# Weight products of the second block as three fp32r products of high and low parts

**Trace summary.** The page is one execution under the profiler, slowest core; times in us unless marked ns, Lnnn a source line. Parts: engine busy times, 40 slices in busy tenths (PEclk is TensorE's granted clock), DMA queues, the critical chain, the costliest instruction groups (busy, mean ns, idle before and its releaser), DMA issues.

```text
span 3158.4 us, 30925 instructions
## 1 busy us (share of the span) xinstructions
PE 2366.3 (75%) x9831; PEld 1544.3 (49%) x9831; DVE 1774.7 (56%) x3782; ACT 703.0 (22%) x1328; POOL 1075.7 (34%) x1103
## 2 busy tenths in 40 slices
PE   6998899998979979985455555558998545455555
PEld 3554778996559857754222222225776322222222
DVE  2342656764456623136777777751213677787774
ACT  1141333332323314401011111111430111111111
POOL 2000000000000000005777777760000677777774
PEclk8999899998889989997777877778999777777777
DMA  8351586662225252137999999994213899999997
GB/s 241 107 184 57 202 300 245 183 212 94 80 80 187 107 206 107 54 133 265 387 407 406 384 400 401 409 372 171 107 54 134 315 400 406 406 404 403 405 401 285
DMA packets 263142, 797.55 MB, mean 253 GB/s; under 512 B 20793, under 2 KB 23065, under 8 KB 262976
## 3 DMA queue, kind: packets, MB, share of 16 engines
q0 software_dynamic: 151264, 542.69, 44.7%
q1 hardware_dynamic: 110736, 250.62, 21.9%
q10 hardware_dynamic: 976, 2.22, 0.2%
HBM read 793.60 MB, written 1.84 MB: 252 GB/s over the span
## 4 chain that ended last, share of the span: by engine, by line
PE 65%; POOL 15%; issue 8%; DMA 5%; DVE 5%; ACT 1%; POOLq 1%; DVEq 0%; ACTq 0%; SPq 0%
PE bank L599 25%; PE bank L1046 15%; POOL big L537 10%; PE bank L827 9%; PE bank L844 8%; POOL ring L537 5%; DMA big<-in_expert_u,picks 2%; PE bank L619 1%; PE bank L740 1%; DMA ring<-in_expert_u,picks 1%; DMA ring<-in_w_ff 1%; DVE xn L1354 1%; PE bank L941 1%; PE bank L748 1%; PE bank L632 1%
## 5 line engine op out<-in xcount | busy, mean ns | idle before, releaser
L1046 PE MATMUL bank<-big,hT 128*128 128x512 f32 x1104 | 505.2, 619 | 470.3 <-ACT hT L1316 470.3
L537 POOL DMA_INDIRECT big<-in_expert_u,picks x336 | 338.1, 1006 | 741.5 <-DVE picks L1819 618.5
L1046 PEld LDWEIGHTS bank<-big,hT 128*128 128x128 f32 x1104 | 219.0, 200 | 754.2 <-ACT hT L1316 486.4
L599 PE MATMUL bank<-hT,ring 128*128 128x256 f32 x1792 | 404.0, 384 | 14.2 <-DMA ring<-in_w_in 8.8
L537 POOL DMA_INDIRECT big<-in_expert_v,picks x368 | 370.0, 1006 | 112.2 <-issue 107.0
L599 PEld LDWEIGHTS bank<-hT,ring 128*128 128x128 f32 x1792 | 339.9, 192 | 60.3 <-DMA ring<-in_w_in 9.2
L1597 DVE TENSOR_TENSOR w_lo<-ring,w_hi 128x1024 fp32r<-128x1024 f32 x192 | 233.4, 1222 | 148.1 <-ACT w_hi L1216 146.8
L1046 PE MATMUL bank<-ring,hT 128*128 128x512 f32 x432 | 196.9, 614 | 154.6 <-ACT hT L1316 154.6
L599 PE MATMUL bank<-ring,hT 128*128 128x512 f32 (+1 forms) x736 | 294.1, 560 | 7.7 <-DVE hT L1411 4.6
L1216 ACT ACTIVATE w_hi<-ring 128x1024 fp32r<-128x1024 f32 x192 | 201.5, 1059 | 322.0 <-PE bank L827 132.9
L1832 DVE CUSTOM_DVE_ANT_0 xn<-big,gate 128x1024 f32<-128x1024 f32 x168 | 205.9, 1226 | 58.3 <-DMA big<-in_expert_u,picks 40.5
(11 more groups left out here) (264 smaller groups left out, 3571.1 us busy)
## 6 DMA issues: line engine op xcount, KB each, us to landing
ring<-in_w_ff SPq DMA_DIRECT2D x48, 2048.0 KB, 7.6
ring<-in_w_in SPq DMA_DIRECT2D x26, 2048.0 KB, 8.9
ring<-in_w_mod SPq DMA_DIRECT2D x24, 2048.0 KB, 11.6
ring<-in_w_out SPq DMA_DIRECT2D x8, 2048.0 KB, 7.8
ring<-in_w_query SPq DMA_DIRECT2D x8, 2048.0 KB, 11.4
big<-in_expert_v,picks POOLq DMA_INDIRECT x368, 6.6
big<-in_expert_u,picks POOLq DMA_INDIRECT x336, 6.5
ring<-in_w_diff_o SPq DMA_DIRECT2D x2, 2048.0 KB, 7.6
```

The costliest lines, as they stand in the source:

```text
L537: pool.indirect_dma_start(out=expert[slot_of[g]], out_offset=None, in_=tables[value], in_offset=bass.IndirectOffsetOnAxis(ap=picks[:, t, k ...
L599: last = nc.tensor.matmul(o, lhs[k], rhs[k], start=k == 0, stop=k == n - 1)
L1046: last = nc.tensor.matmul(outs[half][:, :], diag[:, (freed_p[g] - 1) % NP, :], expert[slot_of[g]][:, half * CH:(half + 1) * CH], start=Fal ...
```

**Old kernel.**

| what | value |
|---|---|
| time, median of 3 | 3167.2 us (3163.67 to 3169.32) |
| profiled execution's own time, its span | 3161.11 us, 3158.4 us |
| mean granted clock of TensorE | 0.872 |
| busy: PE, PE weight load, DVE, ACT, POOL | 2366.3, 1544.3, 1774.7, 703.0, 1075.7 us |
| chain that ended last | PE 65%, POOL 15%, issue 8%, DMA 5%, DVE 5% |
| PE of the fp32 helper L599 in that chain | 25% of the span |
| L1597, DVE subtraction of a quarter 128x1024 | x192, mean 1222 ns |
| L1216, ACT copy of a quarter 128x1024 | x192, mean 1059 ns |

**Task.**

```python
h = rms_norm(x, norm1_g[layer])
proj = h @ w_in[layer]                 # 1024 x 5128: columns, and two row chunks (values)
dq, dk, dv, fq, fk, fv, ff, ga, gb = jnp.split(proj, split_points, axis=-1)
y_diff = diff_attention(dq, dk, dv, rel_bias, diff_lambda[layer], lam_init, diff_subln_g[layer])
y_fox = forgetting_attention(fq, fk, fv, ff + b_forget[layer])
merged = sigmoid(ga) * (y_diff @ w_diff_o[layer]) + sigmoid(gb) * (y_fox @ w_fox_o[layer])
x = x + merged @ w_out[layer]
x = x + peer_ffn(rms_norm(x, norm2_g[layer]), w_query[layer], sub_keys[layer],
                 expert_u[layer], expert_v[layer])   # 8 heads x 16 experts of 16384 per token
```

**Modification.** All 18 weight chunks of a layer, split into 72 quarters, are multiplied as three fp32r products; the small matrix `wff` too. The ring's slots 0 and 1 take the raw chunks, slots 2 and 3 hold four high and four low quarters, in the query stage `big` does, so that 8 gather slots of `big` rather than 12 can be filled ahead of the last scores. ACT makes high parts up to four quarters ahead, DVE low parts; activations are split on their way out of PSUM. The norm vector is multiplied in with the row's factor in one operation, and the vectors of norm 1 and of the last norm are loaded ahead of the layer's end.

```diff
-SEARCH_SLOT = (CHUNKS_B - 4) % SLOTS
+RAW = 2
...
+SPLITS = [(c, i, ROWS_OF if c in (2, 5) else COLS) for c in range(10) for i in range(4)]
+MERGE = len(SPLITS)
+SPLITS += [(10 + a, i, PAIR) for i in range(4) for a in range(2)]
+OUT = len(SPLITS)
+SPLITS += [(c, i, ROWS_OF) for c in (12, 13) for i in range(4)]
+QUERY = len(SPLITS)
+SPLITS += [(c, i, COLS) for c in range(14, 18) for i in range(4)]
...
+        h2_hi = over(hT_at, "h2_hi", [P, KD, SEQ], 0)
+        h2_lo = over(hT_at, "h2_lo", [P, KD, SEQ], 2048)
+        m_hi = over(xn_at, "m_hi", [P, KD, SEQ], 0)
+        m_lo = over_big("m_lo", [P, KD, SEQ], 10240)
+        w2_hi = over(ring_at, "w2_hi", [P, 4, D], 2 * KD * CH)
+        w2_lo = over(ring_at, "w2_lo", [P, 4, D], 3 * KD * CH)
+        q_hi = over_big("q_hi", [P, 4, D], 0)
+        q_lo = over_big("q_lo", [P, 4, D], 4096)
+        ff_hi = over(kT_at, "ff_hi", [P, KD, FH], 512)
+        ff_lo = over(kT_at, "ff_lo", [P, KD, FH], 576)
+        qq = x[:, 2:4, :].rearrange("p a (b n) -> p (a b) n", n=SEQ)
...
-        expert = [big[:, (j + 4) % SLOTS_OWN * D:((j + 4) % SLOTS_OWN + 1) * D] for j in range(SLOTS_OWN)]
+        expert = [big[:, (j + 8) % SLOTS_OWN * D:((j + 8) % SLOTS_OWN + 1) * D] for j in range(SLOTS_OWN)]
...
-                    sp.wait_ge(chunk_used, l * CHUNKS_B + CHUNKS_A + max(0, c - SLOTS + 1))
-                    sp.nop(nofuse=True)
-                    if c == 0:
+                    if c < RAW:
+                        sp.wait_ge(chunk_used, CHUNKS_A)
+                        sp.nop(nofuse=True)
                         sp.wait_ge(lent_free, l + 1)
                         sp.nop(nofuse=True)
-                    if c == SEARCH_SLOT:
-                        sp.wait_ge(scratch_free, l + 1)
+                    else:
+                        sp.wait_ge(S["lo2"], l * PER["lo2"] + SPLITS.index((c - RAW, 3, SPLITS[4 * (c - RAW)][2])) + 1)
                         sp.nop(nofuse=True)
-                    put(src, c % SLOTS)
+                    put(src, c % RAW)
...
+                load(wide[:, :], of_layer("norm1_g_2").broadcast_to([P, D]), S["gain_in"])
+                pool.wait_ge(layer_done, me.at(1, "layer_done"))
...
-                            if g == SLOTS_OWN - 4:
+                            if g == SLOTS_OWN - 8:
...
-            pool.wait_ge(layer_done, 1 + LAYERS)
             load(wide[:, :], A["final_norm_g_2"].rearrange("(o n) -> o n", o=1).broadcast_to([P, D]), final_in)
...
+                def columns(fam, b, m):
+
+                    nonlocal spent
+                    pe.wait_ge(S["lo2"], me.at(m + 1, "lo2"))
                     pe.wait_ge(*me.freed(b % 8))
                     o = me.claim(fam, b % 8)
-                    fill(fam, product(o[:, 0:SEQ],
-                                      [ring[:, slot, k * CH + block * P:k * CH + (block + 1) * P] for k in range(KD)],
-                                      [h2[:, k, :] for k in range(KD)]))
-
-                def tokens(b, slot, t):
-
-                    pe.wait_ge(*me.freed(b % 8))
-                    o = me.claim("proj", b % 8)
-                    fill("proj", product(o[:, :], [h2[:, k, t * P:(t + 1) * P] for k in range(KD)],
-                                         [ring[:, slot, k * CH:(k + 1) * CH] for k in range(KD)]))
-
-
-                for c in range(3):
-                    slot = next_chunk()
-                    for i in range(LAT if c == 2 else 4):
-                        if c == 2:
-                            tokens(b, slot, i)
-                        else:
-                            columns("proj", b, slot, i)
-                        b += 1
-                    used()
+                    hi, lo = split_of(m)
+                    n = 0
+                    for k in range(KD):
+                        at = slice(k * P, (k + 1) * P)
+                        for w, h in ((hi, h2_hi), (hi, h2_lo), (lo, h2_hi)):
+                            last = nc.tensor.matmul(o[:, 0:SEQ], w[:, at], h[:, k, :], start=n == 0, stop=n == 3 * KD - 1)
+                            n += 1
+                            if n == 2:
+                                split_used(last)
+                    spent += 1
+                    fill(fam, last)
+
+                def tokens(o, m, h_hi2, h_lo2):
+
+                    nonlocal spent
+                    pe.wait_ge(S["lo2"], me.at(m + 1, "lo2"))
+                    hi, lo = split_of(m)
+                    last, n = [None, None], 0
+                    for t in range(LAT):
+                        for k in range(2):
+                            kk = 2 * (m % 4) + k
+                            a = slice(t * P, (t + 1) * P)
+                            cut = slice(k * CH, (k + 1) * CH)
+                            for j, (h, w) in enumerate(((h_hi2, hi), (h_hi2, lo), (h_lo2, hi))):
+                                last[t] = nc.tensor.matmul(o[t][:, :], h[:, kk, a], w[:, cut], start=kk == j == 0,
+                                                           stop=kk == KD - 1 and j == 2)
+                                n += 1
+                                if n == 2:
+                                    split_used(last[t])
+                    spent += 1
+                    return last
...
+                for m in range(8):
+                    columns("proj", b, m)
+                    b += 1
+                o = token_banks("proj", (b % 8, (b + 1) % 8))
+                b += 2
+                for m in range(8, 12):
+                    last = tokens(o, m, h2_hi, h2_lo)
+                for ins in last:
+                    fill("proj", ins)
...
+                def his(limit):
+                    nonlocal done
+                    for m in range(done, limit):
+                        c, i, kind = SPLITS[m]
+                        if m == 0:
+                            act.wait_ge(scratch_free, me.layer + 1)
+                            act.nop(nofuse=True)
+                        if i == 0:
+                            act.wait_ge(landed[c % RAW], me.at(16 * (CHUNKS_A // SLOTS + c // RAW + 1), f"landed{c % RAW}"))
+                            act.nop(nofuse=True)
+                        if m >= 4 and not QUERY <= m < QUERY + 4:
+                            act.wait_ge(S["used2"], me.at(m - 3, "used2"))
+                            act.nop(nofuse=True)
+                        hi, lo = split_of(m)
+                        nc.scalar.activation(as_split(hi, kind), raw_of(m), ACT.Copy).then_inc(S["hi2"], 1)
...
+                def transposed_hi():
+                    nonlocal halves
+                    for t in range(LAT):
+                        for half, fam in enumerate(("BxTv", "BxTs")):
+                            act.wait_ge(filled[fam], me.next(fam))
+                            nc.scalar.activation(h2_hi[:, 4 * half:4 * half + 4, t * P:(t + 1) * P],
+                                                 bank[2 * t + half][:, :].rearrange("p (a n) -> p a n", a=4), ACT.Copy
+                                                 ).then_inc(S["half_hi"], 1)
+
+                his(3)
+                transposed_hi()
...
+                    his(DONE_AT[g] + 4)
...
+                def los(limit):
+                    nonlocal done
+                    for m in range(done, limit):
+                        kind = SPLITS[m][2]
+                        hi, lo = split_of(m)
+                        dve.wait_ge(S["hi2"], me.at(m + 1, "hi2"))
+                        v.tensor_tensor(as_split(lo, kind), raw_of(m), as_split(hi, kind), ALU.subtract).then_inc(S["lo2"], 1)
+                    done = max(done, limit)
+
+                def half_lo(fam, b, at, cut):
+                    nonlocal halves
+                    halves += 1
+                    dve.wait_ge(S["half_hi"], me.at(halves, "half_hi"))
+                    free(fam, v.tensor_tensor(h2_lo[:, at, cut], bank[b][:, :].rearrange("p (a n) -> p a n", a=4),
+                                              h2_hi[:, at, cut], ALU.subtract))
...
-                    row_norm(t, xn[:, t, :]).then_inc(S["Bxn"], 1)
-                for t in range(LAT):
-                    dve.wait_ge(filled["BxTv"], me.next("BxTv"))
-                    for i in range(4):
-                        last = v.tensor_scalar(h2[:, i, t * P:(t + 1) * P], bank[2 * t][:, i * P:(i + 1) * P],
-                                               gcol[:, i:i + 1], None, ALU.mult)
-                    free("BxTv", last)
+                    v.scalar_tensor_tensor(xn[:, t, :], x[:, t, :], rst[:, t:t + 1], wide[:, :], ALU.mult, ALU.mult
+                                           ).then_inc(S["Bxn"], 1)
+                los(1)
+                transposed_lo()
+                los(8)
...
+                    los(DONE_AT[g] + 4)
...
-                    v.tensor_tensor(mT[:, j, :], tM[:, 0, :], tM[:, 1, :], ALU.add)
-                    flush().then_inc(S["mT_ready"], 1)
+                    v.tensor_tensor(wd[:, j % 2, :], tM[:, 0, :], tM[:, 1, :], ALU.add)
```

(144 more changed lines are left out.)

80 lines of the change are left out of this document (45 added, 35 removed).

**Forecast.** The prediction took TensorE to bound the second block's dense part: 3167 - 90 (products) + 9 (ACT) + 8 (splits) + 10 (gathers) - 5 (final vector) = 3099, with waits for weights 3104 us; range 3084 to 3142 in 8 of 10 cases.

**Outcome.** Faster: a run takes 1.1% less time than it did.

The changed kernel takes 3134.89 us (median of 4 runs, 3133.43 to 3137.76), the kernel before 3166.71 us beside it (3163.67 to 3169.32): a ratio of 0.989 with a 95% interval of 0.9868 to 0.9913, or 32 us less. The forecast had 63 us less. Layer 1 and layer 2 are from here on the two layers of the second block.

A forecast was written before the change was run, and what follows sets the result against it.

The forecast's parts named there:

- splitting activations and merged rows: Behind norms and transposes: splitting the activations and the merged rows adds some 4 us a layer.
- waits for weights: Only two raw chunks fit the ring, so some waits for weights take the sum from 3099 to about 3104 us.
- four gathers fewer ahead: Expert gathers: only 8 rather than 12 go ahead of the last scores, costing about 5 us a layer.
- A quarter falls from 3.49 to 2.88 us.: TensorE, 56 quarters a layer: three fp32r products replace fp32; with the 16 others, 45 us a layer less.
- ACT and DVE take less than PE a quarter, with four quarters of lead.: Weight splits: ACT needs 1.06 us and DVE 1.22 us a quarter, less than PE's 2.76 us.
- With one more copy ACT comes to 33 of 35 us, so 4 to 5 us a layer go.: Attention stage: ACT, busy 25.86 of 40 us, gets one more copy for some 7 groups, losing 4 to 5 us a layer.
- The final vector no longer waits, 5 us.: End of the kernel: the final norm vector no longer waits for the end, saving about 5 us.
- The strongest way to the other side: Late chunks or in-order copies hold PE 0.6 us on each of 144 quarters, adding 86 us, near 3190 us; slower 0.05.

The follow-up runs named there:

- second trace of the changed kernel: The changed kernel run once more with nothing changed: 3125.84 us, ratio 0.9887 to the kernel before.

**Why the time fell, and by half of what was forecast.**

The main cause of the 32 us is the price of a product on TensorE. The products of a quarter of the weights, 24 fp32r products of 256 columns in place of 8 in fp32, start 0.12 us apart and take 2.88 us, where fp32 took 3.49 us; between two groups of attention heads the time fell by 0.59 us with it, in both layers. With a fourth such product for each quarter (3.84 us) the same kernel took 3253.9 us in its one run, 119 us more, and lay 66 us above the kernel before in the run beside it. The Trainium skill, "FP8 and Floating Point Precision", section "TensorE Precision Notes", says that true FP32 makes four passes through the array, the products of high and low parts. The trace comes near it: 0.436 us for one fp32 product of 256 columns and 0.12 us for one fp32r product are a ratio of 3.6. By these two times three fp32r products are 17% cheaper.

The forecast was 3104 us with a range of 3084 to 3142, and 3134.9 was measured: the direction and the price of a product were right, the gain of 63 us was nearly twice the 32 us that came. The interval of the ratio, 0.9868 to 0.9913, lies wholly below 1; but with a margin of 2% a change of 1.1% counts as the same, to which the forecast had given 0.02. The first products of each stage, the output, the query and the gathers that follow give this ledger for the two layers, by the chains and the POOL timelines of the two traces:

| stage | forecast, us less a layer | layer 1 | layer 2 |
|---|---|---|---|
| first 12 quarters | 7.7 | 7.1 | 5.3 |
| attention, 28 quarters | 12.9 (17.4 less 4.5 for ACT) | 10.6 | 10.6 |
| merge, to the first output product | 4.9 | -4.3 | -4.4 |
| output, norm, to the first query product | 5.6 | 1.0 | 0.9 |
| query, to the gather that its scores let go | 9.8 | 7.9 | 6.5 |
| splitting activations and merged rows | -4 | in the stages | in the stages |
| waits for weights | -2.5 | in the merge | in the merge |
| four gathers fewer ahead | -5 | -5.9 | -5.3 |
| sum | 29 | 16 | 14 |

- "A quarter falls from 3.49 to 2.88 us." Right: 24 products of a quarter between attention groups take 2.87 to 2.93 us.
- "ACT and DVE take less than PE a quarter, with four quarters of lead." This is the step that failed. It compared the engines one by one and left out what else stands in their in-order queues; the lead itself was enough, as no merge product waited for its weights. Two places cost time, in both layers. The first is the merge: the weights of the output stand in ACT's and DVE's queues ahead of the last merged rows. Only two raw slots are left, so their chunk was asked for when chunk 10 had been split, and ACT stood until it landed, 7.8 us after the request. TensorE stopped for 9.0 us behind the merge where it had stopped for 1.5, and the stage went from 29.4 to 33.8 us in place of falling by 4.9. The forecast had 2.5 us a layer for waits for weights. With the merged rows split ahead of the output's weights the stop was 4.0 us and the stage 28.7 us; with the chunk loaded early into other space 5.1 and 29.8 us. Neither shows as a faster kernel in the measured times, 3124.9 and 3126.3 us beside 3125.8 us, as those runs spread over 11 to 39 us; the gain of 3 to 5 us a layer is that of the traces alone.
- The second place is in the attention stage, which fell by 10.6 us where 17.4 us of products went. DVE normalises finished heads for 6.6 us at a stretch, now behind the low part of a quarter, and the next group's scores wait for it. TensorE stopped for 2.4 us, its clock fell, and the interval between two groups grew from 4.99 to 8.59 us in place of falling by 0.6: 4.2 us a layer. With one product of three left out the stop was 6.2 us, with a fourth product 0.5 us. The last 3 quarters of the stage take 1.8 us less for their products, but the time from the last group to the first merge product went from 17.4 to 17.9 us, because the activations of the merge are now split there (TensorE waits for 3.1 us on their low parts, before it waited for 0.95); that is part of the 4 us that the forecast had for such splits.
- "With one more copy ACT comes to 33 of 35 us, so 4 to 5 us a layer go." The stage lost 6.8 us, but for the other reasons just told; that the term was of the right order is luck. ACT came to 38.18 of 40 us and cost nothing measurable there: across those groups each interval fell by the full 0.59 us. ACT sets the pace only once a product is cheaper still: with one product of three left out its copies came 4.82 us apart without a pause, where TensorE's work for a group would have been 4.40 us, and attention fell only from 139.2 to 136.8 us, some 8 us of that being a wait for a chunk. ACT's high part costs 1.04 to 1.06 us. The Trainium skill, "ScalarE: Activation LUTs", section "What ACT_TABLE_LOAD costs", gives 1283 ns for a table load, and the trace has 1.28 us; there are two in each of the later groups, before and after the change, more than the copy itself.
- The output and norm gave 1 us, not 5.6. The output's products took 24.56 rather than 22.1 us, since TensorE had stood still for 9 us and restarted at a clock of 0.50. Two low parts of query quarters (2.35 us) stand on DVE between the output and the norm's sums, where PE waits.
- "Four gathers fewer cost 5 us a layer." Borne out by the traces: the 13th gather went 5.9 and 5.3 us after the one that the scores let go, and 5.0 us in each layer with that edit alone in the kernel before. The times of that kernel, 5 and 9 us above the kernel before in the two runs that can be compared, lie inside its spread of 16 us.
- "The final vector no longer waits, 5 us." From the start of the last product of the gathered rows to the end of the span it was 21.9 us and is 17.8 us, 4.1 us less. The chain before had a 4.00 us load of that vector there:

```profile
3140.52 4.00 DMA wide<-in_final_norm_g
```

The measured sums of the two layers and this are 34 us, and 32 was measured for the whole kernel; the gathers between vary by several us from trace to trace. The strongest way to the other side, a hold of 0.6 us on each of the 144 quarters, didn't come: the stops stand at two places a layer. A kernel with both mends of the merge wasn't tried, nor one with DVE's normalising moved or cut up, so the 4.2 us are read from traces alone.

**What to carry to other kernels.**

When a product is made cheaper on TensorE by work on other engines, it isn't enough to compare each engine's time a piece with TensorE's. Write down what else stands in each in-order queue, long pieces of work above all, and the moment at which the piece's load can be asked for. Splits of the next stage's weights belong behind the last results of this stage, not ahead of them. A busy share near 100%, TensorE's or another engine's, is no proof that the engine is the bound: here ACT was busy for 38.18 of 40 us and cost nothing, and with one product less TensorE showed 39.62 of 40 us while ACT set the pace. Compare the time from one group to the next, before and after.

**What the runs showed that was not expected.**

- A stop of some 9 us before the output let the clock fall to 0.50, and the next 96 products took 24.56 us. The first five quarters of the query took 14.6 us in both layers of the second trace of the changed kernel and 15.9 and 17.3 us in those of the first, so the same code differs by up to 2.7 us, which goes with the clock: PE had stood still for the norm, and in the first trace, layer 2, the clock was at 0.50 for another 7 us after the first transposes.
- With one product of three left out PE was still shown busy for 39.62 of 40 us between the attention groups, at a mean clock of 0.87.
- The stop behind DVE's normalising follows TensorE's own work: 6.2 us with two products, 2.4 us with three, 0.5 us with four, none in fp32. A piece of work that was hidden before the change comes out as soon as the engine above it gets faster.
